# Prompt attention: the order of the score tiles, and the causal mask on VectorE in place of a product

## The chip, the cores and the metric

The kernel runs on one core of a Trainium2 chip. Such a core has TensorE (PE, matrix products into PSUM; its weight loads are listed as PEld), VectorE (DVE), ScalarE (ACT), GpSimd (POOL) and SyncE (SP), which starts transfers. Each follows its own instructions in order, and they wait for each other by semaphores. PSUM has eight banks of 512 float32 columns. The metric is the time of one execution in microseconds of device time.

## The reference, cut to what matters

One layer of a decoder: a prompt of 1024 rows and 8 sequences of 8 new rows, with modulation, a pooling group, attention over 8 heads, an output projection and an MLP, all in float32. The change lies in the attention of the prompt:

```python
def one_block(args):            # one block of 128 queries
    qn_b, qr_b, blk = args
    s = (jnp.einsum('bqhd,bkhd->bhqk', qn_b, k_nope)
         + jnp.einsum('bqhr,bkr->bhqk', qr_b, k_rope)).astype(jnp.float32) * SOFTMAX_SCALE
    qpos = blk * Q_BLOCK + jnp.arange(Q_BLOCK)
    s = jnp.where(qpos[:, None] >= kpos[None, :], s, NEG_INF)
    p = jax.nn.softmax(s, axis=-1).astype(v.dtype)
    return jnp.einsum('bhqk,bkhd->bqhd', p, v)
```

## The kernel before, in words

The stages follow each other: input projection and pooling, attention of the prompt, attention of the new rows against the paged cache, output projection, MLP. Each engine has its own function with the whole order written out by hand.

In prompt attention there are 64 tiles, i = 8 hh + t: head hh, query block t. Tile t has n = 128 (t + 1) key columns. Its way:

- `scores(i)` on TensorE: three products for each half of up to 512 columns (queries and keys are split into a high and a low part), then a product of ident_r and mask_r that adds the causal mask to the last 128 columns (lines 951 and 953). The result lies in two PSUM banks, 4 and 5 for even tiles, 6 and 7 for odd ones.
- `maximum(i)` on VectorE (line 2005): the row maximum over n columns of PSUM.
- `exponentials(i)` on ScalarE (line 1532): exponential of the scores less the maximum, from PSUM into one of three prob buffers, with the row sum.
- `one_over_sum(i)` on VectorE (line 1988), then the scaling of prob on GpSimd (line 617).
- `turn(i)` on TensorE (line 972): transposes of the 128-column blocks of prob, in groups of up to four; the groups alternate between banks 0 and 1. Tiles t of 4 and more have two groups.
- The groups are copied out of PSUM: the first four blocks of a tile with t of 4 and more by ScalarE (`first_four`, line 1516), all others by VectorE (`the_rest`, line 1982).
- `values` on TensorE (line 989): products with the values for four query blocks at once, into bank 2. ScalarE copies its upper half (`out_lo`, line 1524), VectorE adds both (`out_sum`, line 1993).

All engines loop over i in steps. In step i TensorE issues scores(i+2) and then turn(i); ScalarE first_four(i) and then exponentials(i+2); VectorE the_rest(i-1), one_over_sum(i+1), maximum(i+2). Other work is hung on fixed steps t of a head: the queries of the next head are turned in steps 1 and 3 (`turn_q`, line 916, with a split on ScalarE and VectorE, lines 1495 and 1957); the keys of the head after that are made in step 4 (`make_k`, line 932, split in lines 1504 and 1966), not in heads 6 and 7; value products in steps 0, 1 and 5; products for the modulation in steps 6 and 7 (line 387), whose row is copied by ScalarE in step 7 (line 1553) and turned at the start of step 0 of the next head (`mods_back`, line 393). `out_sum` comes last in steps 1 and 5.

Of the kernel before, what the change touches and what calls it, by code (L numbers as in the profile page):

```python
# [140 lines left out]
def build(nc, x_p, x_s, cache_lat, cache_kr, state, table, c_p, c_s, w_mod, b_mod, g_mix, w_in, g_q, w_uq,  # L141
# [36 lines left out]
    def sm(name, shape, dt=F32):  # L178
        n = 4
        for s in shape[1:]:  # L180
            n *= s
        o = small[0]
        small[0] = o + (n + 31) // 32 * 32
        assert small[0] <= X0, (name, small[0] - X0)
        return at(name, shape, dt, o)

    ident = sm("ident", [P, P])
    ident_r = sm("ident_r", [P, P], F32R)
    mask_r = sm("mask_r", [P, P], F32R)
    ones = sm("ones", [P, P])  # L190
    modT = sm("modT", [P, 48, 10])
    vecT = sm("vecT", [P, NV])
# [94 lines left out]
    qT_hi = at("qT_hi", [DQ, 2, TP], F32R, R0 + 74752)  # L287
    qT_lo = at("qT_lo", [DQ, 2, TP], F32R, R0 + 82944)
    qh = at("qh", [P, PT, DQ], F32, R0 + 91136)
    prob = at("prob", [P, 3, TP], F32, X0)  # L290
    o_lo = at("o_lo", [DV, 2, 512], F32, X0 + 12288)
    kT_hi = at("kT_hi", [DQ, 4, TP], F32R, H0)
    kT_lo = at("kT_lo", [DQ, 4, TP], F32R, H0 + 16384)
    silu2 = at("silu2", [P, KD, 32], F32, X0 + 16896)
    wuk_raw = at("wuk_raw", [P, CC, 2 * DN], F32, R0 + 98304)
    wuk_hi = at("wuk_hi", [P, CC, 2 * DN], F32R, R0 + 99328)
    wuk_lo = at("wuk_lo", [P, CC, 2 * DN], F32R, R0 + 96256)
    nmx = at("nmx", [P, 4], F32, X0 + 16384)
    den = at("den", [P, 4], F32, X0 + 16416)
    rden = at("rden", [P, 4], F32, X0 + 16448)  # L300


    qs = at("qs", [TS, H * DQ], F32, X0 + 17920)
# [4 lines left out]
    qr4 = at("qr4", [P, TILES, NB, 64], F32, X0 + 4096)  # L308
    s_sb = at("s_sb", [P, 2, HALF + NS], F32, X0 + 12288)
    oT = at("oT", [P, CC, H, NB, NS], F32, X0 + 28736)  # L310
    latn = at("latn", [P, CC, TS], F32, H0 + 32768)
    o_b = at("o_b", [P, C], F32, X0 + 33344)
    mx5 = at("mx5", [P, 2 * NPAIR + 1], F32, X0 + 34368)
    den5 = at("den5", [P, 2 * NPAIR + 1], F32, X0 + 34432)
# [246 lines left out]
    def _(g):  # L561
# [51 lines left out]
        for i in range(NT):  # L613
            hh, t = i // PT, i % PT
            n = (t + 1) * P
            g.wait_ge(sem("rden"), i + 1)
            g.tensor_scalar(prob[:, i % 3, :n], prob[:, i % 3, :n], rden[:, i % 4:i % 4 + 1], 1.0, ALU.mult, ALU.mult)\  # L617
             .then_inc(sem("p_ready"), 1)
            if t == 0 and hh % 2 == 0 and hh + 2 < H:
                split_wuk(hh // 2 + 1)  # L620
# [79 lines left out]
    def _(pe):  # L700
# [235 lines left out]
        def scores(i):  # L936

            hh, t = i // PT, i % PT
            u = hh % 2
            if t == 0:  # L940
                pe.wait_ge(sem("q_lo"), 2 * hh + 2)
                pe.wait_ge(sem("k_lo"), 4 * (hh // 2) + 4)
                pe.wait_ge(sem("kr_lo"), min(hh, 3) + 1)
            if i >= 2:
                pe.wait_ge(sem("exp"), i - 1)
            n = (t + 1) * P
            at0 = 2048 + 1024 * (i % 2)
            for k0 in range(0, n, 512):
                k1 = min(n, k0 + 512)
                for q, (a, x) in enumerate(products(qT_hi, qT_lo, kT_hi, kT_lo)):  # L950
                    pe.matmul(psa[:, at0 + k0:at0 + k1], a[:, u, t * P:t * P + P], x[:, hh % 4, k0:k1],  # L951
                              start=(q == 0), stop=(q == 2 and k1 < n))
            pe.matmul(psa[:, at0 + n - P:at0 + n], ident_r[:, :], mask_r[:, :], start=False, stop=True)\
              .then_inc(sem("s_mm"), 1)

        def turn(i):

            hh, t = i // PT, i % PT
            pe.wait_ge(sem("p_ready"), i + 1)
            for j0 in range(0, t + 1, 4):  # L960
                group = groups_turned(i) - (t + 1 - j0 + 3) // 4
                out = bank(group % 2)
                if group >= 2:
                    h2, k2 = (group - 2) // 12, (group - 2) % 12
                    if k2 < 4:
                        pe.wait_ge(sem("pt_v"), 8 * h2 + k2 + 1)
                    elif k2 % 2 == 0:
                        pe.wait_ge(sem("pt_a"), 4 * h2 + (k2 - 4) // 2 + 1)
                    else:
                        pe.wait_ge(sem("pt_v"), 8 * h2 + 4 + (k2 - 5) // 2 + 1)  # L970
                for j in range(j0, min(j0 + 4, t + 1)):
                    mm = pe.transpose(out[:, (j - j0) * P:(j - j0) * P + P], prob[:, i % 3, j * P:j * P + P], ident[:, :])  # L972
                mm.then_inc(sem("pt_mm"), 1)

        def values(hh, w, tiles):
# [50 lines left out]
        for m in range(2):  # L1026
            make_k(m)
        make_v(7)
        scores(0)
        scores(1)  # L1030
        for i in range(NT):
            hh, t = i // PT, i % PT
            if t == 0 and hh >= 1:
                mods_back(hh - 1)
                values(hh - 1, 1, range(4))
            if t == 1 and hh >= 1:
                values(hh - 1, 1, range(4, 8))
            if t in (1, 3) and hh + 1 < H:
                turn_q(hh + 1, t // 2)
            if t == 4 and hh + 2 < H:  # L1040
                make_k(hh + 2)
            if t == 5:
                values(hh, 0, range(4))
            if t == 6:
                mods(hh, range(4))
            if t == 7:
                mods(hh, range(4, KD))
            if i + 2 < NT:
                scores(i + 2)
# [286 lines left out]
    def _(act):  # L1336
# [182 lines left out]

        def out_lo(hh, w):  # L1520
            act.wait_ge(sem("pv_mm"), 2 * hh + w + 1)
            if 2 * hh + w >= 2:
                act.wait_ge(sem("o_sum"), 2 * hh + w - 1)
            act.activation(o_lo[:, w, :], bank(2)[DV:P, :], ACT.Copy).then_inc(sem("o_lo_done"), 1)

        def exponentials(i):
            t = i % PT
            n = (t + 1) * P
            act.wait_ge(sem("neg"), i + 1)
            if i >= 3:  # L1530
                act.wait_ge(sem("pt_mm"), groups_turned(i - 3))
            act.activation(prob[:, i % 3, 0:n], psa[:, 2048 + 1024 * (i % 2):2048 + 1024 * (i % 2) + n], ACT.Exp,  # L1532
                           bias=nmx[:, i % 4:i % 4 + 1], accum_out=den[:, i % 4:i % 4 + 1]).then_inc(sem("exp"), 1)

        for w in range(2):
            q_hi(0, w)
        for m in range(2):
            k_hi(m)
        exponentials(0)
        exponentials(1)  # L1540
        for i in range(NT):
            hh, t = i // PT, i % PT
# [12 lines left out]
            if i + 2 < NT:
                exponentials(i + 2)
        for k in range(4):
            act.wait_ge(sem("wukT_mm"), k + 1)
            act.activation(wukT[:, 2 * k:2 * k + 2, :], bank(4 + k)[0:DN, :].rearrange("p (h c) -> p h c", h=2), ACT.Copy)\
# [161 lines left out]
    def _(v):  # L1721
# [3 lines left out]

        v.wait_ge(sem("consts"), 16)
        v.tensor_copy(ident[:, :], cst[:, K_ID:K_ID + P])
        v.tensor_copy(ident_r[:, :], cst[:, K_ID:K_ID + P])
        v.tensor_copy(mask_r[:, :], cst[:, K_MASK:K_MASK + P])
# [253 lines left out]

        def one_over_sum(i):
            v.wait_ge(sem("exp"), i + 1)
            if i >= 4:
                v.wait_ge(sem("p_ready"), i - 3)
            v.reciprocal(rden[:, i % 4:i % 4 + 1], den[:, i % 4:i % 4 + 1]).then_inc(sem("rden"), 1)  # L1988

        def out_sum(hh, w):  # L1990
            v.wait_ge(sem("o_lo_done"), 2 * hh + w + 1)
            u = hh % 2
            tt(cat[u * DV:u * DV + DV, 4 + hh // 2, 512 * w:512 * w + 512], bank(2)[0:DV, :], o_lo[:, w, :], ALU.add)\
                .then_inc(sem("o_sum"), 1)

        def mods_in(hh):
# [3 lines left out]
        def maximum(i):  # L2000
            n = (i % PT + 1) * P
            v.wait_ge(sem("s_mm"), i + 1)
            if i >= 4:
                v.wait_ge(sem("exp"), i - 3)
            v.reduce_max(nmx[:, i % 4:i % 4 + 1], psa[:, 2048 + 1024 * (i % 2):2048 + 1024 * (i % 2) + n], axis=AX_X, negate=True)\  # L2005
             .then_inc(sem("neg"), 1)

        v.wait_ge(sem("lat_out"), 64)
# [8 lines left out]
        tt(latn[:, :, :], latT_hi[:, :, TP:T].bitcast(F32), latT_lo[:, :, TP:T].bitcast(F32), ALU.add).then_inc(sem("latn"), 1)  # L2017
        maximum(0)
        maximum(1)
        one_over_sum(0)  # L2020
        for i in range(NT):
            hh, t = i // PT, i % PT
            if i >= 1:
                the_rest(i - 1)
            if i + 1 < NT:
                one_over_sum(i + 1)
            if t == 0 and hh >= 1:
                mods_in(hh - 1)
            if t in (1, 3) and hh + 1 < H:
                q_lo(hh + 1, t // 2)  # L2030
            if t == 4 and hh + 2 < H:
                k_lo(hh + 2)
            if i + 2 < NT:
                maximum(i + 2)
            if t == 1 and hh >= 1:
                out_sum(hh - 1, 1)
            if t == 5:
# [301 lines left out]
```

## Time and profile before

| | |
|---|---|
| median of 3 runs | 1518.94 us (1517.63 to 1522.5) |
| profiled execution | 1525.56 us, span 1523.8 us |
| TensorE busy | 1484.7 us, 97% of the span |
| VectorE busy | 673.6 us, 44% |
| ScalarE busy | 429.7 us, 28% |
| GpSimd busy | 374.2 us, 25% |
| mean granted clock of TensorE | 0.987 of full speed |

The profile records one execution; its span runs from the first to the last instruction. Matrix products are pipelined and their ends are modelled, so a busy TensorE isn't TensorE at its peak, and the durations of neighbouring products overlap: the distance between their starts says more. The time before an instruction in which its engine was idle is put down to whatever released it last.

### The profile page before, as it was taken

Reading aid. Unit: us, or ns where it says so; the run is one execution under the profiler, and the core shown is the slowest. Engines: PE = TensorE matmul, PEld = TensorE weight load, DVE = VectorE, ACT = ScalarE, POOL = GpSimd, SP = SyncE. Lnnn points to the kernel's source line nnn. Section 1 sums busy time; section 2 is a strip of 40 time slices with the busy share of each in tenths; the row PEclk is TensorE's granted clock in tenths of the full one; section 3 lists DMA queues with packets and bytes.
Section 4 is the critical chain, followed back from the end, with each engine's and each line's share of the span. In section 5 each row is a group of like instructions: output and inputs, shape, how many; then the busy total and the mean of one; then the engine's idle time right before and its main releaser. Section 6 shows DMA issues by size and latency. Waiting matters only on the chain.

```text
span 1523.8 us, 23716 instructions
## 1 busy us (share of the span) xinstructions
PE 1484.7 (97%) x9766; PEld 1332.0 (87%) x9766; DVE 673.6 (44%) x1476; ACT 429.7 (28%) x924; POOL 374.2 (25%) x278
## 2 busy tenths in 40 slices
PE   6999999999999999999999999999999999999998
PEld 4899776666766766699999999999999999999997
DVE  4836666565443343637653233232323323223245
ACT  5421655555333333322230210202102020120244
POOL 0032042222411111421061510605116051150400
PEclk8999999999899999999999999999999999999999
DMA  9611333323724444350020210302103021030103
GB/s 351 228 49 57 107 107 108 125 85 123 277 98 167 153 153 154 119 164 6 23 84 29 70 42 1 110 1 71 41 1 111 1 75 38 6 106 1 42 1 118
DMA packets 92443, 137.18 MB, mean 90 GB/s; under 512 B 13708, under 2 KB 64856, under 8 KB 88104
## 3 DMA queue, kind: packets, MB, share of 16 engines
q1 hardware_dynamic: 82229, 93.37, 18.6%
q0 software_dynamic: 5760, 37.75, 7.0%
q10 hardware_dynamic: 4346, 4.54, 0.9%
q8 instruction: 78, 1.28, 0.3%
q14 instruction: 30, 0.24, 0.1%
HBM read 121.98 MB, written 13.79 MB: 89 GB/s over the span
## 4 chain that ended last, share of the span: by engine, by line
PE 90%; DVE 4%; issue 2%; DMA 2%; ACT 2%; POOL 0%; SPq 0%; DVEq 0%; ACTq 0%
PE psa L1241 25%; PE psa L1255 24%; PE psa L1219 6%; PE psa L1091 4%; PE psa L1118 4%; PE psa L769 3%; PE psa L1158 3%; PE psa L835 3%; PE psa L989 3%; PE psa L951 2%; PE psa L1121 2%; DMA wm<-in_w_mod 2%; PE psa L972 1%; PE psa L850 1%; PE psa L1142 1%
## 5 line engine op out<-in xcount | busy, mean ns | idle before, releaser
L1241 PE MATMUL psa<-hhi,wr 128*128 128x384 f32 (+1 forms) x1536 | 374.5, 326 | 0.0
L1241 PEld LDWEIGHTS psa<-hhi,wr 128*128 128x128 f32 x1536 | 270.8, 188 | 0.1
L1255 PE MATMUL psa<-g_hi,wd_hi 128*128 128x384 f32 (+1 forms) x768 | 251.3, 327 | 0.0
L1241 PE MATMUL psa<-hlo,wr 128*128 128x384 f32 (+1 forms) x768 | 250.3, 326 | 0.0
L1255 PE MATMUL psa<-g_hi,wd_lo 128*128 128x384 f32 (+1 forms) x768 | 250.3, 326 | 0.0
L1255 PE MATMUL psa<-g_lo,wd_hi 128*128 128x384 f32 (+1 forms) x768 | 250.2, 326 | 0.0
L1674 ACT ACTIVATE g_relu<-psa 128x384 f32<-128x384 f32 (+1 forms) x96 | 45.4, 473 | 600.9 <-PE psa L1241 600.9
L2163 DVE SCALAR_TENSOR_TENSOR xT<-psa,modT,xT 128x384 f32<-128x384 f32 (+1 forms) x216 | 123.2, 571 | 191.4 <-PE psa L1255 161.0
L567 POOL TENSOR_SCALAR wr<-wraw 128x1024 fp32r<-128x1024 f32 x34 | 36.4, 1069 | 567.7 <-PE psa L1241 492.9
L2230 DVE TENSOR_TENSOR psa<-psa,g_relu 128x384 f32<-128x384 f32 (+1 forms) x96 | 52.2, 544 | 261.3 <-ACT g_relu L1674 261.3
L1241 PEld LDWEIGHTS psa<-hlo,wr 128*128 128x128 f32 x768 | 144.1, 188 | 0.1
L1255 PEld LDWEIGHTS psa<-g_lo,wd_hi 128*128 128x128 f32 x768 | 144.2, 188 | 0.0
L1255 PEld LDWEIGHTS psa<-g_hi,wd_hi 128*128 128x128 f32 x768 | 144.2, 188 | 0.0
L1255 PEld LDWEIGHTS psa<-g_hi,wd_lo 128*128 128x128 f32 x768 | 144.2, 188 | 0.0
L568 POOL TENSOR_TENSOR wr<-wraw,wr 128x1024 fp32r<-128x1024 f32 x34 | 82.7, 2434 | 2.8
L1578 ACT ACTIVATE kt<-psa 128x512 f32<-128x512 f32 x64 | 37.9, 592 | 144.8 <-PE psa L1091 144.8
L617 POOL TENSOR_SCALAR prob<-prob,rden 128x128 f32<-128x128 f32 (+3 forms) x64 | 47.5, 745 | 126.0 <-DVE rden L1988 125.8
L568 POOL TENSOR_TENSOR wd_lo<-wraw,wd_hi 128x1024 fp32r<-128x1024 f32 x32 | 76.9, 2403 | 2.7
L632 POOL DMA_INDIRECT page<-in_cache_latent,idx x32 | 30.2, 943 | 169.5 <-PE psa L1158 159.5
L1091 PE MATMUL psa<-ident,page 128*128 128x128 f32 x512 | 70.0, 282 | 0.8 <-DVEq L155 0.8
L1091 PEld LDWEIGHTS psa<-ident,page 128*128 128x128 f32 x512 | 58.4, 144 | 11.2 <-issue 10.1
L1532 ACT ACTIVATE prob<-psa,nmx 128x128 f32<-128x128 f32 (+3 forms) x64 | 47.4, 740 | 69.6 <-DVE nmx L2005 68.8
(313 smaller groups left out, 2442.6 us busy)
## 6 DMA issues: line engine op xcount, KB each, us to landing
wmod<-in_w_mod SPq DMA_DIRECT2D x8, 2048.0 KB, 8.5
wraw<-in_w_up SPq DMA_DIRECT2D x32, 512.0 KB, 4.0
wraw<-in_w_down SPq DMA_DIRECT2D x32, 512.0 KB, 3.2
wm<-in_w_mod SPq DMA_DIRECT2D x4, 2048.0 KB, 19.0
x_scr<-xT SPq DMA_DIRECT2D x1, 4352.0 KB, 19.6
wraw<-in_w_out SPq DMA_DIRECT2D x8, 512.0 KB, 5.6
out_y_p<-yst SPq DMA_DIRECT2D x8, 512.0 KB, 2.6
xstage<-in_x_prompt SPq DMA_DIRECT2D x3, 1024.0 KB, 10.6
```

Of the source, the lines that this page charges most:

```text
L568: return g.tensor_tensor(lo, src, hi.bitcast(F32), ALU.subtract)
L617: g.tensor_scalar(prob[:, i % 3, :n], prob[:, i % 3, :n], rden[:, i % 4:i % 4 + 1], 1.0, ALU.mult, ALU.mult)\
L769: mm = pe.matmul(bank(2 * (t % 3) + half)[:n, 0:w1 - w0], x[:, c, t * P:t * P + n], w[:, c, w0:w1], start=(c == 0 and q == 0), stop=(c == ...
L835: mm = pe.matmul(bank(U_BANKS[m][b])[:, :N], w[:, c, :], x[:, c, c0:c0 + N], start=(c == 0 and q == 0), stop=(c == KD - 1 and q == 2))
L1091: mm = pe.transpose(bank(G % 3)[:, j * P:j * P + P], page[:, b % 2, 8 * k + 4 * (i // 2) + j, i % 2 * P:i % 2 * P + P], ident[:, :])
L1118: pe.matmul(bank(4)[64 * h:64 * h + 64, :], q_f[:, c, b, :], kt[:, u, h, c, :], start=(c == 0), stop=False)
L1219: mm = pe.matmul(out[:, :N], w[:, c * P:c * P + P], x[:, c, c0:c0 + N], start=(c == 0 and q == 0), stop=(c == KD - 1 and q == 2))
L1241: mm = pe.matmul(out[:, :N], w[:, c * P:c * P + P], x[:, c, c0:c0 + N], start=(c == 0 and q == 0), stop=(c == KD - 1 and q == 2))
L1255: mm = pe.matmul(out[:, :N], w[:, c, n * P:n * P + P], x[:, c, c0:c0 + N], start=(c == 0 and q == 0), stop=(c == FG - 1 and q == 2))
L1532: act.activation(prob[:, i % 3, 0:n], psa[:, 2048 + 1024 * (i % 2):2048 + 1024 * (i % 2) + n], ACT.Exp, bias=nmx[:, i % 4:i % 4 + 1], accu ...
L2163: v.scalar_tensor_tensor(out=xT[:, n, c0:c0 + N], in0=out[:, 0:N], scalar=modT[:, n + m, 0:1], in1=xT[:, n, c0:c0 + N], op0=ALU.mult, op1= ...
L2230: tt(out, out, g_relu[:, f, c0:c0 + N], ALU.mult).then_inc(sem("g_sq"), 1)
```

## The change

Scores get banks tile by tile: tiles 0 to 3 of a head one bank each (4, 5, 6, 7), tiles 4 and 6 the banks 4 and 5, tiles 5 and 7 the banks 6 and 7. In place of one tile two steps ahead, tiles 4, 5, 6 and 7 of a head are issued in its steps 1, 2, 3 and 4, tiles 0 and 1 of the next head in step 5, its tiles 2 and 3 in step 6, and none in steps 7 and 0; the first four tiles of head 0 come ahead of the loop. Scores, maxima and exponentials follow this table, the reciprocals one step later. Every tile of a head has its own prob buffer, so prob is held back only by the same tile of the head before. The product that adds the mask is gone: VectorE adds the mask to the last 128 columns in PSUM, waits for that addition, and then takes the maximum. The lower output half has one buffer in place of two. The wait for the next queries and keys is split into halves.

```diff
+SCORES_AT = ((), (4,), (5,), (6,), (7,), (8, 9), (10, 11), ())
+SCORE_BANK = (4, 5, 6, 7, 4, 6, 4, 6)
+SCORE_FREE = (-1, -1, 0, 0, 2, 4, 5, 6)
+def scores_at(i):
+    return [j for j in (i - i % PT + k for k in SCORES_AT[i % PT]) if j < NT]
...
-    prob = at("prob", [P, 3, TP], F32, X0)
-    o_lo = at("o_lo", [DV, 2, 512], F32, X0 + 12288)
+    prob_long = at("prob_long", [P, 4, TP], F32, X0)
+    prob_short = [at(f"prob_short{t}", [P, (t + 1) * P], F32, X0 + 25088 + 256 * t * (t + 1)) for t in range(4)]
+    o_lo = at("o_lo", [DV, 512], F32, H0 + 32768)
...
+    def score(i):
+        at0 = 512 * SCORE_BANK[i % PT]
+        return psa[:, at0:at0 + (i % PT + 1) * P]
...
# TensorE
+            if t in (0, 4):
+                pe.wait_ge(sem("q_lo"), 2 * hh + 1 + t // 4)
+                pe.wait_ge(sem("k_lo"), 4 * (hh // 2) + 2 + t // 2)
             if t == 0:
-                pe.wait_ge(sem("q_lo"), 2 * hh + 2)
-                pe.wait_ge(sem("k_lo"), 4 * (hh // 2) + 4)
                 pe.wait_ge(sem("kr_lo"), min(hh, 3) + 1)
-            if i >= 2:
-                pe.wait_ge(sem("exp"), i - 1)
+            if hh or t >= 4:
+                pe.wait_ge(sem("exp"), PT * hh + SCORE_FREE[t])
...
-            pe.matmul(psa[:, at0 + n - P:at0 + n], ident_r[:, :], mask_r[:, :], start=False, stop=True)\
-              .then_inc(sem("s_mm"), 1)
+            mm.then_inc(sem("s_mm"), 1)
...
-        scores(0)
-        scores(1)
+        for j in range(4):
+            scores(j)
...
-            if i + 2 < NT:
-                scores(i + 2)
+            for j in scores_at(i):
+                scores(j)
...
# ScalarE
-            if i >= 3:
-                act.wait_ge(sem("pt_mm"), groups_turned(i - 3))
+            if i >= PT:
+                act.wait_ge(sem("pt_mm"), groups_turned(i - PT))
...
             first_four(i)
-            if i + 2 < NT:
-                exponentials(i + 2)
+            for j in scores_at(i):
+                exponentials(j)
...
# VectorE
         def maximum(i):
             n = (i % PT + 1) * P
             v.wait_ge(sem("s_mm"), i + 1)
...
+            last = score(i)[:, i % PT * P:]
+            chain(tt(last, last, mask[:, :], ALU.add))
+            v.reduce_max(nmx[:, i % 8:i % 8 + 1], score(i), axis=AX_X, negate=True)\
              .then_inc(sem("neg"), 1)
...
-        one_over_sum(0)
+        for j in range(4):
+            one_over_sum(j)
+            if j < 2:
+                maximum(j + 2)
         for i in range(NT):
             hh, t = i // PT, i % PT
             if i >= 1:
                 the_rest(i - 1)
-            if i + 1 < NT:
-                one_over_sum(i + 1)
+            for j in scores_at(i - 1) if i else ():
+                one_over_sum(j)
...
-            if i + 2 < NT:
-                maximum(i + 2)
+            for j in scores_at(i):
+                maximum(j)
             if t == 1 and hh >= 1:
                 out_sum(hh - 1, 1)
```

`chain` makes VectorE wait on its own semaphore until the instruction has ended.

## Rows read from the trace of the kernel before

**Rows 1.** Busy time by stretch, prompt attention, sum over 204.5 to 388 us.
```profile
sum 183.50, PE 175.59 PEld 121.79 DVE 112.95 ACT 99.58 POOL 55.29; mean PE 21.95 PEld 15.22 DVE 14.12 ACT 12.45 POOL 6.91
```

**Rows 2.** Waits of TensorE, 204 to 390 us: us in total, times, longest.
```profile
PE psa L972 <- DVE pt L1982: 3.5, 8, 0.7
```

**Rows 3.** One head in order of time: start, us, engine, line, operation, [idle before].
```profile
295.26 0.96 PE L393 MATMUL psa<-pick,modrow 128*128 128x9 f32 x8
...
298.12 0.44 PE L951 MATMUL psa<-kT_hi,qT_hi 96*128 96x384 f32 x1
...
298.82 0.28 PE L972 MATMUL psa<-ident,prob 128*128 128x128 f32 x1
...
300.46 0.64 PE L916 MATMUL psa<-ident,qh 128*96 128x128 f32 x4
...
302.44 0.68 DVE L2005 TENSOR_REDUCE nmx<-psa 128x1 f32<-128x512 f32 x1
...
303.15 0.69 ACT L1532 ACTIVATE prob<-psa,nmx 128x512 f32<-128x512 f32 x1 [1.35 <-DVE nmx L2005]
...
306.03 0.17 DVE L1988 RECIPROCAL rden<-den 128x1 f32<-128x1 f32 x1 [0.49 <-ACT prob L1532]
...
307.11 0.94 DVE L2005 TENSOR_REDUCE nmx<-psa 128x1 f32<-128x768 f32 x1
...
309.11 0.17 DVE L1988 RECIPROCAL rden<-den 128x1 f32<-128x1 f32 x1 [0.46 <-ACT prob L1532]
...
311.03 1.09 DVE L2005 TENSOR_REDUCE nmx<-psa 128x1 f32<-128x896 f32 x1
...
312.04 0.28 DVE L1982 COPY pt<-psa 128x128 f32<-128x128 f32 x1
...
313.29 0.16 DVE L1988 RECIPROCAL rden<-den 128x1 f32<-128x1 f32 x1 [0.97 <-ACT prob L1532]
...
313.37 1.22 DVE L2005 TENSOR_REDUCE nmx<-psa 128x1 f32<-128x1024 f32 x1
...
314.51 0.67 DVE L1993 TENSOR_TENSOR cat<-psa,o_lo 64x512 f32<-64x512 f32 x1
...
315.11 0.41 DVE L1982 COPY pt<-psa 128x256 f32<-128x256 f32 x1
...
315.86 0.16 DVE L1988 RECIPROCAL rden<-den 128x1 f32<-128x1 f32 x1 [0.35 <-ACT prob L1532]
```

**Rows 4.** The same view, start of the next head.
```profile
317.18 0.60 ACT L1553 ACTIVATE modrow<-psa 128x512 f32<-128x512 f32 x1 [0.45 <-PE psa L387]
...
318.46 0.96 PE L393 MATMUL psa<-pick,modrow 128*128 128x9 f32 x8
```

**Rows 5.** Groups by line and shape, VectorE additions in PSUM: busy, mean | idle before.
```profile
L2233 DVE TENSOR_TENSOR g_lo<-psa,g_hi 128x384 fp32r<-128x384 f32 x64 | 35.7, 557 | 3.9
...
L2160 DVE TENSOR_TENSOR tmp_s<-psa,modT 128x64 f32<-128x64 f32 x72 | 16.1, 224 | 62.7 <-PE psa L1255 56.3 <-PE psa L1219 6.2
...
L2230 DVE TENSOR_TENSOR psa<-psa,g_relu 128x320 f32<-128x320 f32 x32 | 16.0, 499 | 66.3 <-ACT g_relu L1674 66.3
```

**Rows 6.** Chain that ended last, in order of time: the mask product.
```profile
298.92 0.06 PE psa L953
```

**Rows 7.** The same chain, first value products of heads 6 and 7.
```profile
342.68 1.94 PE psa L989 x8
...
364.92 1.94 PE psa L989 x8
```

**Rows 8.** In order of time, head 0: a reduction, the modulation turn at its end.
```profile
211.40 0.82 DVE L2005 TENSOR_REDUCE nmx<-psa 128x1 f32<-128x640 f32 x1
...
225.60 0.96 PE L393 MATMUL psa<-pick,modrow 128*128 128x9 f32 x8
```

**Rows 9.** Busy time by stretch, length, PE, PEld, DVE, ACT, POOL busy, then PEclk.
```profile
205.00:207.00 2.00, 0.68 (x6) 0.53 (x5) 1.51 (x5) 0.91 (x4) 0.79 (x2) 1.00 0.38 144
...
648.00:650.00 2.00, 0.59 (x2) 0.59 (x3) 1.75 (x2) 0.00 (x0) 1.71 (x2) 0.60 0.10 29
```

More of the change, by code:

```diff
@@ L187, in build @@
     ident = sm("ident", [P, P])
-    ident_r = sm("ident_r", [P, P], F32R)
-    mask_r = sm("mask_r", [P, P], F32R)
+    mask = sm("mask", [P, P])
     ones = sm("ones", [P, P])
@@ L297, in build @@
     wuk_lo = at("wuk_lo", [P, CC, 2 * DN], F32R, R0 + 96256)
-    nmx = at("nmx", [P, 4], F32, X0 + 16384)
-    den = at("den", [P, 4], F32, X0 + 16416)
-    rden = at("rden", [P, 4], F32, X0 + 16448)
+    nmx = at("nmx", [P, 8], F32, X0 + 16384)
+    den = at("den", [P, 8], F32, X0 + 16416)
+    rden = at("rden", [P, 8], F32, X0 + 16448)
     qs = at("qs", [TS, H * DQ], F32, X0 + 17920)
@@ L310, in build @@
     oT = at("oT", [P, CC, H, NB, NS], F32, X0 + 28736)
-    latn = at("latn", [P, CC, TS], F32, H0 + 32768)
+    latn = at("latn", [P, CC, TS], F32, gate_at)
     o_b = at("o_b", [P, C], F32, X0 + 33344)
@@ L348, in bank, with prob @@
         return psa[:, 512 * i:512 * i + 512]
+    def prob(i):
+        t = i % PT
+        return prob_short[t][:, :] if t < 4 else prob_long[:, t - 4, 0:(t + 1) * P]
+    def score(i):
+        at0 = 512 * SCORE_BANK[i % PT]
+        return psa[:, at0:at0 + (i % PT + 1) * P]
     block = block_ctx.enter_context(nc.Block())
@@ L616, in _ @@
             g.wait_ge(sem("rden"), i + 1)
-            g.tensor_scalar(prob[:, i % 3, :n], prob[:, i % 3, :n], rden[:, i % 4:i % 4 + 1], 1.0, ALU.mult, ALU.mult)\
+            g.tensor_scalar(prob(i)[:, :n], prob(i)[:, :n], rden[:, i % 8:i % 8 + 1], 1.0, ALU.mult, ALU.mult)\
              .then_inc(sem("p_ready"), 1)
@@ L939, in scores @@
             u = hh % 2
+            if t in (0, 4):
+                pe.wait_ge(sem("q_lo"), 2 * hh + 1 + t // 4)
+                pe.wait_ge(sem("k_lo"), 4 * (hh // 2) + 2 + t // 2)
             if t == 0:
-                pe.wait_ge(sem("q_lo"), 2 * hh + 2)
-                pe.wait_ge(sem("k_lo"), 4 * (hh // 2) + 4)
                 pe.wait_ge(sem("kr_lo"), min(hh, 3) + 1)
-            if i >= 2:
-                pe.wait_ge(sem("exp"), i - 1)
+            if hh or t >= 4:
+                pe.wait_ge(sem("exp"), PT * hh + SCORE_FREE[t])
             n = (t + 1) * P
-            at0 = 2048 + 1024 * (i % 2)
+            out = score(i)
             for k0 in range(0, n, 512):
@@ L950, in scores @@
                 for q, (a, x) in enumerate(products(qT_hi, qT_lo, kT_hi, kT_lo)):
-                    pe.matmul(psa[:, at0 + k0:at0 + k1], a[:, u, t * P:t * P + P], x[:, hh % 4, k0:k1],
-                              start=(q == 0), stop=(q == 2 and k1 < n))
-            pe.matmul(psa[:, at0 + n - P:at0 + n], ident_r[:, :], mask_r[:, :], start=False, stop=True)\
-              .then_inc(sem("s_mm"), 1)
+                    mm = pe.matmul(out[:, k0:k1], a[:, u, t * P:t * P + P], x[:, hh % 4, k0:k1],
+                                   start=(q == 0), stop=(q == 2))
+            mm.then_inc(sem("s_mm"), 1)
         def turn(i):
@@ L971, in turn @@
                 for j in range(j0, min(j0 + 4, t + 1)):
-                    mm = pe.transpose(out[:, (j - j0) * P:(j - j0) * P + P], prob[:, i % 3, j * P:j * P + P], ident[:, :])
+                    mm = pe.transpose(out[:, (j - j0) * P:(j - j0) * P + P], prob(i)[:, j * P:j * P + P], ident[:, :])
                 mm.then_inc(sem("pt_mm"), 1)
@@ L1521, in out_lo @@
             act.wait_ge(sem("pv_mm"), 2 * hh + w + 1)
-            if 2 * hh + w >= 2:
-                act.wait_ge(sem("o_sum"), 2 * hh + w - 1)
-            act.activation(o_lo[:, w, :], bank(2)[DV:P, :], ACT.Copy).then_inc(sem("o_lo_done"), 1)
+            if 2 * hh + w >= 1:
+                act.wait_ge(sem("o_sum"), 2 * hh + w)
+            act.activation(o_lo[:, :], bank(2)[DV:P, :], ACT.Copy).then_inc(sem("o_lo_done"), 1)
         def exponentials(i):
@@ L1529, in exponentials @@
             act.wait_ge(sem("neg"), i + 1)
-            if i >= 3:
-                act.wait_ge(sem("pt_mm"), groups_turned(i - 3))
-            act.activation(prob[:, i % 3, 0:n], psa[:, 2048 + 1024 * (i % 2):2048 + 1024 * (i % 2) + n], ACT.Exp,
-                           bias=nmx[:, i % 4:i % 4 + 1], accum_out=den[:, i % 4:i % 4 + 1]).then_inc(sem("exp"), 1)
+            if i >= PT:
+                act.wait_ge(sem("pt_mm"), groups_turned(i - PT))
+            act.activation(prob(i)[:, 0:n], score(i), ACT.Exp, bias=nmx[:, i % 8:i % 8 + 1],
+                           accum_out=den[:, i % 8:i % 8 + 1]).then_inc(sem("exp"), 1)
         for w in range(2):
@@ L1538, in _ @@
             k_hi(m)
-        exponentials(0)
-        exponentials(1)
+        for j in range(4):
+            exponentials(j)
         for i in range(NT):
@@ L1554, in _ @@
             first_four(i)
-            if i + 2 < NT:
-                exponentials(i + 2)
+            for j in scores_at(i):
+                exponentials(j)
         for k in range(4):
@@ L1727, in _ @@
         v.tensor_copy(ident[:, :], cst[:, K_ID:K_ID + P])
-        v.tensor_copy(ident_r[:, :], cst[:, K_ID:K_ID + P])
-        v.tensor_copy(mask_r[:, :], cst[:, K_MASK:K_MASK + P])
+        v.tensor_copy(mask[:, :], cst[:, K_MASK:K_MASK + P])
         v.tensor_copy(mask_new[:, :], cst[0:NS, K_NEW:K_NEW + 64])
@@ L1985, in one_over_sum @@
             v.wait_ge(sem("exp"), i + 1)
-            if i >= 4:
-                v.wait_ge(sem("p_ready"), i - 3)
-            v.reciprocal(rden[:, i % 4:i % 4 + 1], den[:, i % 4:i % 4 + 1]).then_inc(sem("rden"), 1)
+            if i >= 8:
+                v.wait_ge(sem("p_ready"), i - 7)
+            v.reciprocal(rden[:, i % 8:i % 8 + 1], den[:, i % 8:i % 8 + 1]).then_inc(sem("rden"), 1)
         def out_sum(hh, w):
@@ L1992, in out_sum @@
             u = hh % 2
-            tt(cat[u * DV:u * DV + DV, 4 + hh // 2, 512 * w:512 * w + 512], bank(2)[0:DV, :], o_lo[:, w, :], ALU.add)\
+            tt(cat[u * DV:u * DV + DV, 4 + hh // 2, 512 * w:512 * w + 512], bank(2)[0:DV, :], o_lo[:, :], ALU.add)\
                 .then_inc(sem("o_sum"), 1)
@@ L2002, in maximum @@
             v.wait_ge(sem("s_mm"), i + 1)
-            if i >= 4:
-                v.wait_ge(sem("exp"), i - 3)
-            v.reduce_max(nmx[:, i % 4:i % 4 + 1], psa[:, 2048 + 1024 * (i % 2):2048 + 1024 * (i % 2) + n], axis=AX_X, negate=True)\
+            if i >= 8:
+                v.wait_ge(sem("exp"), i - 7)
+            last = score(i)[:, i % PT * P:]
+            chain(tt(last, last, mask[:, :], ALU.add))
+            v.reduce_max(nmx[:, i % 8:i % 8 + 1], score(i), axis=AX_X, negate=True)\
              .then_inc(sem("neg"), 1)
@@ L2019, in _ @@
         maximum(1)
-        one_over_sum(0)
+        for j in range(4):
+            one_over_sum(j)
+            if j < 2:
+                maximum(j + 2)
         for i in range(NT):
```

## The prediction

> **What bounds the kernel now.** The page comes first: TensorE is busy for 97% of the span, VectorE for 44% (the table above), so a gain must come out of TensorE's work or its idle time, and a loss appears wherever another engine keeps TensorE waiting. The change touches one stage, prompt attention, 204 to 388 us, and the table of busy time by stretch shows that stage alone: TensorE 175.6 of 183.5 us, VectorE 113.0 [rows 1]. So 7.9 us are idle, about 1 us a head. The list of waits of TensorE says for whom: VectorE's copy of turned probabilities, 3.5 us in 8 waits [rows 2]; little else. Then the order of time of one head [rows 3]. Its reader is to see a ring between two engines that run strictly in order: VectorE reduces tile j, ScalarE takes its exponential, VectorE's next reciprocal waits for that, and only behind it stands the reduction of tile j+1. In the long tiles this ring never rests: reduction of tile 5 at 307.11, reciprocal at 309.11, reduction of tile 6 at 311.03, reciprocal at 313.29, reduction of tile 7 at 313.37, reciprocal at 315.86. VectorE is idle for 9 us of 23, but inside the ring, waiting for exponentials. A head takes 23.20 us (318.46 less 295.26) [rows 3, 4].
>
> **What goes.** The 64 mask products. On the chain that ended last one is worth 0.06 us [rows 6]: 3.8 us of TensorE in all, of use only where TensorE sets the pace. The constant ident_r goes with them, and the buffers move; neither has a place on the path.
>
> **What comes.** 64 adds of 128 columns in PSUM on VectorE, each waited for before its reduction. There is no such row. An addition out of PSUM takes 224 ns at 64 columns and 499 ns at 320 [rows 5]; on the line between them 128 columns take 0.29 us. The wait for an own result leaves 3.9 us over 64, 0.06 each [rows 5]. So 0.35 a tile. Bounds: below, 0.22 (64 columns and no wait); above, 0.56 (320 columns and the wait). I take 0.35, since 128 is nearer to 64. They do not fit into VectorE's idle time: each stands in the ring, between two waits.
>
> The Trainium skill (VectorE: DVE Perf Modes, The DRAIN you can't avoid) says that a semaphore after each VectorE instruction costs nothing extra. The row shows 0.06 us behind such a wait [rows 5]. By the page the sum below would be some 3.5 us less, an estimate. The same page advises fewer instructions (Rules for kernel authors), which speaks against this change.
>
> **What moves.** Tiles 4 to 7 are scored, reduced and exponentiated one step earlier, at steps 1 to 4; tiles 0 to 3 of the next head at steps 5 and 6; steps 7 and 0 have none. On VectorE the copy of turned tile i-1 stands first in step i, so behind the reduction of step i-1. Before, that reduction was of tile i+1, now it is of tile i+2. TensorE turns tile i in two groups, into banks 0 and 1, and the second group waits for that copy. This is what becomes late: the scores are ready sooner, but the bank is free one whole ring turn later. Behind that turn on TensorE's queue stand the value products, the modulation products and the next scores. GpSimd's scaling keeps its order and gets its reciprocals earlier than the turns; SP's loads for the next head hang on turns and modulation products as before, so no transfer moves ahead of another.
>
> **One head, walked.** Time 0 is the start of the first turn of queries (300.46) [rows 3]; all durations are from there.
> Tile 4: before, the first reduction of this part began at 1.98 (302.44); ScalarE's output copy and the query split, which set that, stay. So add at 1.98, reduction 2.33 to 3.14 (0.81, between 0.68 at 512 columns and 0.94 at 768). Output sum and a copy follow, 0.67 and 0.41; reciprocal 4.22, next add 0.08 later, 4.30.
> Tile 5: 0.35 and 0.94 to 5.59; reciprocal 1.06 later (308.05 to 309.11), 6.65. The second query split takes 1.08 (306.03 to 307.11).
> Tile 6: add 7.73, reduction's end 9.17 (0.35 and 1.09), reciprocal 1.17 later, 10.34. The key split takes 1.92 (309.11 to 311.03).
> Tile 7: add 12.26, reduction's end 13.83 (0.35 and 1.22). Only now the copy of tile 4, 0.28, free at 14.03. TensorE gets to the second group of tile 5 at about 12.5 and waits 1.5 us. Reciprocal 1.27 after the reduction, 15.10.
> Tiles 8 and 9: reductions of 0.29 and 0.42 (on the line of the others) with two adds end at 16.59; output sum and copy, then two reciprocals, to 17.64. Tiles 10 and 11: 0.55, 0.68 and two adds, end 19.57. The copy of tile 6 (0.54) frees a bank at 20.05; the exponential of tile 11 (0.69) and the modulation row (0.60) [rows 3, 4] end on ScalarE at 20.9. At 20.95 the next head's modulation turn begins; from there to its turn of queries TensorE needs 2.86 and 1.64 (295.26 to 298.12, 298.82 to 300.46), 4.50, with no scores between.
> Period 25.45, against 23.20: **2.25 us more a head**. TensorE's own work shrinks by 0.5 a head, yet its idle time grows from 1 to nearly 4.
>
> **The sum.** Heads 1 to 5 are such heads: 11.25. Head 0 gets four tiles ahead of its loop in place of two: I put tile 4's add at about 211.2, where its reduction stood at 211.40 [rows 8]; from there 18.97 less 0.13 (no output sum) brings the modulation turn to 230.0, against 225.60 [rows 8]: 4.4. It pays for tiles of the next head, which the last head gets back. Head 6 has no key split (1.92 falls to 0.08): 23.6 against 22.24 (342.68 to 364.92) [rows 7], 1.4. Head 7 has neither split and only four tiles: 0, with up to 1.5 more possible. Together 17. The profiled execution took 1525.56 us (span 1523.8), so 1542.6 profiled; it lies 6.6 above the median of the runs, so **1536 us** there. With the add at its lower bound, 59 adds on the path make it 7.4 less, 1528.5; at the upper bound 12.4 more, 1548.5.
>
> **Rivals.** 0.3% is 4.6 us, about what this kernel's measurement can tell from no change.
> *TensorE sets the pace and the early scores close its gaps* (faster). It would win the 3.8 us of products and the 7.9 us of idle time [rows 1, 6]: 1507. For it: TensorE has 22 of 23 us in work. Against: the waits to be closed are for VectorE, which gets more to do. It decides once ring and turn together take less than 23.2 us a head, 2.25 less than I find. Chance 0.10.
> *The adds fall into VectorE's idle time* (same). 14.1 and 2.8 of 23 us would fit; then only the products are won, and a little is lost at the copies: 1515 to 1520. Against: that idle time is the ring's. Chance 0.12.
> *The clock falls too.* With more idle time TensorE's granted clock might drop to the lower level. It stayed at 1.00 in a stretch at the stage's start with 0.68 of 2 us busy, and fell to 0.60 (between the levels of 2.4 GHz, 1.00, and 1.2 GHz, 0.50) in one with 0.59 of 2 [rows 9]. Waits of 1.5 us each look too short; if it fell, part would hide in TensorE's waits, and perhaps 1.5 a head would be added: 1548. Chance 0.08.
>
> My forecast has 0.70. Slower by over 0.3%: 0.78; within: 0.12; faster: 0.10. The range runs from the upper part of the second rival to beyond the add's upper bound, 1518 to 1550; the forecast's own is 1528 to 1549.
>
> **What would show it.** Right: heads of about 25.5 us, by the distance between modulation turns; adds of about 0.29 us; TensorE's waits for the copy of turned probabilities up from 3.5 to over 15 us, longest before tile 5's second group; scores never waited for; prompt stage some 17 us longer and all else unchanged. Wrong, if the copies come before the long reductions, if the adds take under 0.2 us, or if TensorE's gaps lie elsewhere than at the turns.

## The result, and the profile after

| | before | after |
|---|---|---|
| median of 3 runs | 1518.94 us | 1538.09 us (1534.59 to 1539.08) |
| profiled execution, span | 1525.56 us, 1523.8 us | 1534.59 us, 1532.8 us |
| TensorE busy, share of the span | 1484.7 us, 97% | 1479.8 us, 97% |
| VectorE busy, share of the span | 673.6 us, 44% | 691.5 us, 45% |

The ratio is 1.0104, with a 95% interval of 1.0058 to 1.0149. The change made the kernel slower by about 1%: 19.2 us by the medians, where 17 were forecast; the interval reaches from 8.8 to 22.6 us.

The two profiled executions lie only 9.0 us apart in their spans, and TensorE's clock fell at different places in them. The cost of the change is therefore read from its own stage, by the starts of the modulation turns (the first work of each head). After:

```profile
228.13 1.06 PE L413 MATMUL psa<-pick,modrow 128*128 128x9 f32 x8 [0.18 <-ACT modrow L1573]
...
303.61 1.06 PE L413 MATMUL psa<-pick,modrow 128*128 128x9 f32 x8 [0.17 <-ACT modrow L1573]
...
354.12 0.61 PE L413 MATMUL psa<-pick,modrow 128*128 128x9 f32 x4 [0.18 <-ACT modrow L1573]
```

Five heads take 354.12 less 228.13, so 25.20 us each. Before, the same five take 341.68 less 225.60, so 23.22 each (the one of [rows 3, 4] 23.20). All starts of the two kernels, from the same view (the distance to the start before it in brackets):

| turn | before | after |
|---|---|---|
| 1 | 225.60 | 228.13 |
| 2 | 248.82 (23.22) | 253.34 (25.21) |
| 3 | 272.02 (23.20) | 278.41 (25.07) |
| 4 | 295.26 (23.24) | 303.61 (25.20) |
| 5 | 318.46 (23.20) | 328.91 (25.30) |
| 6 | 341.68 (23.22) | 354.12 (25.21) |
| 7 | 363.92 (22.24) | 377.33 (23.21) |
| 8 | 386.98 (23.06) | 400.82 (23.49) |

The stage, from VectorE's first instruction on a score to the last turn, takes 386.98 less 205.71, 181.27 us, before, and 400.82 less 204.39, 196.43 us, after: 15.2 us more. The rest of the span gives back 6.1: the stage starts 1.3 us earlier, and what follows its last turn takes 4.8 us less. At both places the profile of before has a fall of the clock that the one of after lacks; that these falls are the whole reason is not shown. Busy time by stretch, before (the columns are those of [rows 9]):

```profile
184.00:186.00 2.00, 2.00 (x10) 2.00 (x9) 1.24 (x2) 0.73 (x2) 0.00 (x0) 0.55 0.82 223
...
396.00:402.00 6.00, 5.18 (x25) 5.00 (x25) 1.71 (x3) 1.19 (x2) 2.87 (x4) 0.50 0.91 346
```

The same view after:

```profile
184.00:186.00 2.00, 2.00 (x12) 1.91 (x12) 1.03 (x1) 1.36 (x3) 0.00 (x0) 1.00 0.66 171
...
206.00:208.00 2.00, 1.66 (x7) 1.53 (x8) 1.55 (x5) 1.39 (x5) 1.92 (x5) 0.50 0.03 9
208.00:210.00 2.00, 2.00 (x9) 1.81 (x8) 1.48 (x5) 0.81 (x3) 1.18 (x2) 0.50 0.00 0
...
390.00:404.00 14.00, 12.29 (x90) 7.15 (x92) 7.83 (x15) 6.95 (x14) 6.08 (x6) 1.00 0.46 171
```

The last column but two is the granted clock. The profiled execution of before ran at 0.55 ahead of the stage and at 0.50 just behind it; that of after had 1.00 at both places and 0.50 in head 0. The profiled execution of before also lay 6.6 us above its median and that of after 3.5 below, so the medians differ by more than the profiles.

The new addition, from the groups by line and shape over the stage, and TensorE's waits from 204 to 410 us (us in total, times, longest):

```profile
L2025 DVE TENSOR_TENSOR psa<-psa,mask 128x128 f32<-128x128 f32 x64 | 18.5, 290 | 2.7 <-PE psa L972 2.3
```

```profile
PE psa L992 <- DVE pt L2001: 11.8, 22, 1.2
PE psa L936 <- DVE cat L2012: 3.4, 6, 0.7
PE psa L992 <- POOL prob_short L637: 2.5, 1, 2.5
PE psa L972 <- ACT prob_long L1552: 1.5, 3, 0.5
```

The addition takes 0.29 us. The wait for VectorE's copy of turned probabilities has grown from 3.5 us [rows 2] to 11.8; that for free score banks is small. One head in order of time answers to [rows 3], now with an addition ahead of each reduction:

```profile
308.16 0.64 PE L936 MATMUL psa<-ident,qh 128*96 128x128 f32 x4
...
310.14 0.28 DVE L2025 TENSOR_TENSOR psa<-psa,mask 128x128 f32<-128x128 f32 x1
310.46 0.82 DVE L2026 TENSOR_REDUCE nmx<-psa 128x1 f32<-128x640 f32 x1
...
312.44 0.28 DVE L2025 TENSOR_TENSOR psa<-psa,mask 128x128 f32<-128x128 f32 x1
312.75 0.96 DVE L2026 TENSOR_REDUCE nmx<-psa 128x1 f32<-128x768 f32 x1
313.63 0.55 DVE L2001 COPY pt<-psa 128x384 f32<-128x384 f32 x1
314.77 0.16 DVE L2007 RECIPROCAL rden<-den 128x1 f32<-128x1 f32 x1 [0.59 <-ACT prob_long L1552]
315.25 0.69 DVE L1976 SCALAR_TENSOR_TENSOR qT_lo<-psa,qT_hi 96x512 fp32r<-96x512 f32 x1 [0.32 <-ACT qT_hi L1515]
315.86 0.28 DVE L2025 TENSOR_TENSOR psa<-psa,mask 128x128 f32<-128x128 f32 x1
316.18 1.09 DVE L2026 TENSOR_REDUCE nmx<-psa 128x1 f32<-128x896 f32 x1
...
320.35 0.30 DVE L2025 TENSOR_TENSOR psa<-psa,mask 128x128 f32<-128x128 f32 x1
320.69 1.23 DVE L2026 TENSOR_REDUCE nmx<-psa 128x1 f32<-128x1024 f32 x1
321.83 0.28 DVE L2001 COPY pt<-psa 128x128 f32<-128x128 f32 x1
322.17 0.44 PE L992 MATMUL psa<-ident,prob_long 128*128 128x128 f32 x2 [1.15 <-DVE pt L2001]
323.19 0.16 DVE L2007 RECIPROCAL rden<-den 128x1 f32<-128x1 f32 x1 [1.08 <-ACT prob_long L1552]
```

The reader is to see that in these lines VectorE is idle ahead of the reciprocals, waiting for ScalarE's exponentials, and once, for 0.32 us, ahead of a split, for ScalarE's part of it. Each addition stands behind a reciprocal or a split and ahead of the reduction that the next exponential needs. None lies in the idle time.

### The profile page after: what moved, and what is told of

Read it like the earlier page. It is cut to its first block, busy times and chain, and to the rows that moved or that the text cites. A ratio compares the mean times of both kernels' runs of the same rounds, so it can differ in the third digit from the quotient of the medians.

```text
span 1532.8 us, 23647 instructions
## 1 busy us (share of the span) xinstructions
PE 1479.8 (97%) x9702; PEld 1323.1 (86%) x9702; DVE 691.5 (45%) x1539; ACT 428.6 (28%) x924; POOL 373.7 (24%) x278
## 4 chain that ended last, share of the span: by engine, by line
PE 87%; DVE 5%; issue 3%; ACT 2%; DMA 2%; SPq 0%; DVEq 0%; POOL 0%; ACTq 0%; POOLq 0%
PE psa L1261 25%; PE psa L1275 24%; PE psa L1239 6%; PE psa L1111 4%; PE psa L1138 4%; PE psa L789 4%; PE psa L1178 3%; PE psa L855 3%; PE psa L1141 2%; PE psa L1009 2%; DMA wm<-in_w_mod 2%; PE psa L972 1%; DVE nmx L2026 1%; PE psa L870 1%; PE psa L1162 1%
## 5 line engine op out<-in xcount | busy, mean ns | idle before, releaser
L2087 DVE COPY kt<-psa 128x512 f32<-128x512 f32 x64 | 44.3, 692 | 42.0 <-PE psa L1111 41.9
L1138 PE MATMUL psa<-kt,q_f 128*64 128x512 f32 x256 | 62.0, 605 | 0.0
## 6 DMA issues: line engine op xcount, KB each, us to landing
x_scr<-xT SPq DMA_DIRECT2D x1, 4352.0 KB, 19.2
```

The costliest lines, as they stand in the source:

```text
L1138: pe.matmul(bank(4)[64 * h:64 * h + 64, :], q_f[:, c, b, :], kt[:, u, h, c, :], start=(c == 0), stop=False)
```

## The experiments

Two theories stood. By the ring theory the additions lengthen the ring of reduction, exponential and reciprocal, whatever the order of the tiles. By its rivals the new order (the late copies) costs the time, or the additions fall into idle time. The runs of before beside these kernels had a median of 1520.74 us with the first four and 1518.57 us with the others. "Head" is the mean distance of modulation turns over heads 1 to 5, from one profiled execution; it is 23.22 before and 25.20 in the changed kernel.

| kernel | median, us | ratio (95%) | head, us |
|---|---|---|---|
| new order, mask as a product | 1520.55 | 1.0007 (0.9992 to 1.0021) | 23.02 |
| old order, mask added | 1531.04 | 1.0078 (1.0057 to 1.0099) | 24.88 |
| copy ahead of the reductions | 1555.73 | 1.0225 (1.0199 to 1.0251) | 28.12 |
| additions in the idle time | 1521.53 | 1.0014 (0.9998 to 1.0031) | 23.48 |
| additions twice | 1556.71 | 1.0248 (1.0210 to 1.0287) | 28.13 |
| additions early, splits late | 1514.25 | 0.9967 (0.9950 to 0.9984) | 22.24 |
| new order, product, splits late | 1517.65 | 0.9984 (0.9966 to 1.0001) | 22.39 |
| before, splits late | 1514.91 | 0.9966 (0.9949 to 0.9983) | 22.42 |

**The order alone.** The new order stays, and the mask is a product again.

```diff
-                                   start=(q == 0), stop=(q == 2))
-            mm.then_inc(sem("s_mm"), 1)
+                                   start=(q == 0), stop=(q == 2 and k1 < n))
+            pe.matmul(out[:, n - P:n], ident_r[:, :], mask_r[:, :], start=False, stop=True).then_inc(sem("s_mm"), 1)
...
-            chain(tt(last, last, mask[:, :], ALU.add))
```

> The changed order and banks, but the causal mask again added by TensorE's product; VectorE adds nothing. Ring theory (the adds and the long reductions stand in one ring of reduction, exponential and reciprocal, which sets a head's 25.2 us): a head loses 8 adds of about 0.33, so 22.5 to 22.9 us, the whole run 1519 to 1524 us, within 0.4% of before. Rival, the order (the copy of turned probabilities behind a longer reduction) is what costs: heads stay at 24.5 to 25.2 us, 1533 to 1538 us.

It measured 1520.55 us, no different from before, with heads of 23.02, a little above the range given. TensorE's waits for the copy are back at the size of [rows 2]:

```profile
PE psa L993 <- DVE pt L2003: 2.7, 6, 0.6
```

The order that puts these copies behind longer reductions costs nothing as long as the reductions are on time. As the cause, the late copies fall.

**The additions alone.** The order is that of before, with the product replaced by the addition.

```diff
...
+            at0 = 2048 + 1024 * (i % 2)
+            last = psa[:, at0 + n - P:at0 + n]
+            chain(tt(last, last, mask[:, :], ALU.add))
             v.reduce_max(nmx[:, i % 4:i % 4 + 1], ...
```

> The order and banks of before, but the mask added by VectorE as in the change. Ring theory: the adds of tiles 3 to 7 come in series before the copies that TensorE waits for, 1.6 to 2.2 us a head, so 24.7 to 25.3 us a head and 1529 to 1534 us. Rival, the adds fall into VectorE's idle time and only the new order costs: heads of 23.0 to 23.4 us, 1515 to 1520 us.

Heads are 24.88, 1.66 more than before, and the kernel takes 1531.04 us. Most of the loss comes from the additions alone, where no score and no reciprocal has been moved: by the stage, 12.5 of the 15.2 us (398.44 less 204.64 is 193.80). The order alone takes no longer there than before (384.18 less 203.78, 180.40), so the remaining 2.7 come only when both are together. TensorE's waits show that the loss then turns up at several places:

```profile
PE psa L970 <- DVE pt L1979: 8.6, 18, 1.1
PE psa L915 <- DVE cat L1990: 5.2, 6, 0.9
PE psa L950 <- ACT prob L1530: 3.0, 4, 1.8
```

So which wait of TensorE grows says where it meets the ring, not what lengthened it.

**The additions twice.** The changed kernel, with a second addition of the mask behind the first, each waited for (the mask is then added twice).

```diff
             chain(tt(last, last, mask[:, :], ALU.add))
+            chain(tt(last, last, mask[:, :], ALU.add))
```

> The changed kernel with a second addition of the mask behind the first, waited for as well (scores that are masked get the mask twice). Ring theory: each of 8 adds a head lies in the ring, so 8 times 0.33, 2.5 to 2.7 us more a head than the change's 25.2, 27.7 to 27.9 us, and 17 to 20 us more in all, 1554 to 1558 us. Rival, VectorE's idle time takes some of it: under half of that, below 1547 us.

Heads 1 to 3 take 27.87, 27.73 and 27.87, 2.6 more than after's 25.20; 8 additions of 0.33 are 2.64. Every further addition shows in full. Head 4 takes 29.32, at a mean granted clock of 0.88, so here falls of the clock may have reached the period; heads 1 and 5 took 27.87 at 0.94. TensorE's waits for the copy grow with it:

```profile
PE psa L992 <- DVE pt L2001: 23.0, 25, 1.5
```

**The copy first.** In the changed kernel the copy of turned tile i, which stood first in step i+1, goes ahead of the reductions of step i.

```diff
-            if i >= 1:
-                the_rest(i - 1)
             for j in scores_at(i - 1) if i else ():
                 one_over_sum(j)
...
+            the_rest(i)
             for j in scores_at(i):
                 maximum(j)
```

> The changed kernel, but VectorE copies turned tile i in step i ahead of that step's reductions, not behind them. Ring theory: TensorE's waits for copies fall from 11.8 to under 5 us, but the copies of tiles 1 to 4 now stand in the ring, where they had filled the wait for an exponential: 25.2 to 26.2 us a head, 1537 to 1544 us. Rival, TensorE's waits for the banks are themselves the loss: about 1.5 us less a head, 1526 to 1530 us.

The rival, by which early copies give time back, falls; but the ring theory's own number was too low, too: 1555.73 us against at most 1544. TensorE's waits, and VectorE in order of time:

```profile
PE psa L972 <- ACT prob_long L1552: 13.9, 16, 1.3
PE psa L413 <- ACT modrow L1573: 12.3, 7, 1.9
```

```profile
269.99 0.17 DVE L2007 RECIPROCAL rden<-den 128x1 f32<-128x1 f32 x1 [0.24 <-ACT prob_long L1552]
270.07 0.54 DVE L2001 COPY pt<-psa 128x384 f32<-128x384 f32 x1
270.52 0.29 DVE L2025 TENSOR_TENSOR psa<-psa,mask 128x128 f32<-128x128 f32 x1
270.85 0.96 DVE L2026 TENSOR_REDUCE nmx<-psa 128x1 f32<-128x768 f32 x1
272.86 0.16 DVE L2007 RECIPROCAL rden<-den 128x1 f32<-128x1 f32 x1 [1.06 <-ACT prob_long L1552]
```

The waits for the copy are gone, and others of more than twice their size stand in their place. In the changed kernel the copy at 313.63 ran while VectorE had to wait for the exponential anyway (it leaves 0.59 of idle time ahead of the reciprocal). Here the copy stands between reciprocal and addition, where nothing hides it. Heads 2 to 4 took 27.04, 27.22 and 27.03 at a granted clock of 1.00 (261 to 342 us), 1.9 more than after. Heads 1 and 5, 28.88 and 30.43, hold stretches at lower clocks (0.83 from 230 to 240 us, 0.56 from 342 to 346), in the middle of the stage, where the changed kernel had 1.00 from 215 to 384 us.

**The additions in the idle time.** The same additions, issued apart from the reduction, ahead of the reciprocal's wait; the reduction waits for its addition's count.

```diff
...
+            for j in scores_at(i) if t != 1 else ():
+                add_mask(j)
             for j in scores_at(i - 1) if i else ():
                 one_over_sum(j)
...
+            for j in scores_at(i) if t == 1 else ():
+                add_mask(j)
             for j in scores_at(i):
                 maximum(j)
```

> The changed kernel, but VectorE adds the mask to a step's tiles before it waits for the reciprocal of the step before (tile 4 apart), so that the adds of tiles 5 to 9 fill the wait for an exponential. Ring theory: 5 adds of 0.33 leave the ring, 23.3 to 23.8 us a head, 1525 to 1529 us. Rival, VectorE's amount of work or the order costs: no change, 1535 to 1539 us.

Heads are 23.48, within the range given; the total, 1521.53 us, came out somewhat better than expected and is within the measurement's reach of before. The number of additions and their durations are the same as in the changed kernel; only their place differs. That gives 1.72 of the 1.98 us a head back.

**The splits late.** On top of that, VectorE's second query split and its key split, which stand in the same place of the ring, are moved one step on, behind the copy and ahead of the reciprocal's wait.

```diff
                 the_rest(i - 1)
+            if t == 4 and hh + 1 < H:
+                q_lo(hh + 1, 1)
+            if t == 5 and hh + 2 < H:
+                k_lo(hh + 2)
...
-            if t in (1, 3) and hh + 1 < H:
-                q_lo(hh + 1, t // 2)
-            if t == 4 and hh + 2 < H:
-                k_lo(hh + 2)
+            if t == 1 and hh + 1 < H:
+                q_lo(hh + 1, 0)
```

> The early adds of the run before, and VectorE's second query split and its key split moved one step later, behind the copies of tiles 3 and 4, where they fill the wait for an exponential. Ring theory: 2 to 2.4 us leave a ring of 23.4 us, so that TensorE's own 21 us set the pace: heads of 21.2 to 22.0 us, 1509 to 1514 us, faster than both kernels. Rival, a head is at TensorE's pace already at 23.4: no change, 1520 to 1523 us.

It took 1514.25 us, 0.33% less than before, with heads of 22.24; both are a little more than expected. VectorE in order of time:

```profile
305.40 0.29 DVE L2024 TENSOR_TENSOR psa<-psa,mask 128x128 f32<-128x128 f32 x1
306.08 0.16 DVE L2007 RECIPROCAL rden<-den 128x1 f32<-128x1 f32 x1 [0.39 <-ACT prob_long L1552]
306.16 1.09 DVE L2032 TENSOR_REDUCE nmx<-psa 128x1 f32<-128x896 f32 x1
```

From the reciprocal to the reduction of the tile with 896 columns it is 0.08 us, where the changed kernel took 1.41 (314.77 to 316.18).

Two more kernels ask what this gain owes to the change: the same move of the splits in the new order with the product,

> The changed order with the mask as a product, and the two splits moved one step later in the same way. Ring theory: the ring of 23.0 us falls under TensorE's 21.6 us with the products: heads of 21.6 to 22.3 us, 1512 to 1516 us, some 3 us behind the run with early adds, which has no products. Rival: no change from 1520 us.

and in the kernel before.

> The kernel before, with nothing but the two splits moved one step later on VectorE. Ring theory: TensorE waits for about 1 us a head there, and its work is 22.2: heads of 22.3 to 22.8 us, 1515 to 1518 us, so that the new order is worth a little only when the ring is short. Rival, the new order alone makes the gain of the two runs above: 1519 to 1521 us here.

The first took 1517.65 us, less of a gain than expected and not clear of none. The second took 1514.91 us, as good as the version with the additions (1514.25, their intervals overlap). So the gain is that of the moved splits; neither the early scores nor the spared products show in the total. In the kernel before with late splits TensorE hardly waits for the ring any more:

```profile
PE psa L916 <- DVE cat L1993: 1.8, 6, 0.4
PE psa L951 <- ACT prob L1532: 1.3, 1, 1.3
...
PE psa L972 <- DVE pt L1982: 0.2, 1, 0.2
```

At 22.4 us a head it is close to TensorE's own pace. The mask products that the version with additions spares there (0.5 a head by [rows 6]) bring its head only to 22.24, with 3.4 us left in waits for the output sum, and its head 0 ends 3.2 us later (228.28 against 225.06), at a lower granted clock: 0.69 from 205 to 215 us, where the other has 1.00.

## Why the prediction was right

The direction and the mechanism held, and the size nearly: 1536 forecast, 1538.09 measured. That the total came so near is in part luck. The stage, where all of the forecast's 17 us were to arise, grew by 15.2; the other 4 of the medians' 19.2 lie elsewhere or in the spread of three runs each, and no run tells which. For the profiled execution 1542.6 was forecast and 1534.59 measured, since the two profiles part by 6.1 us outside the stage. By the forecast's own steps:

| step | forecast | measured |
|---|---|---|
| addition | 0.29 | 0.29 |
| addition and wait | 0.35 | 0.32 |
| heads 1 to 5, each | +2.25 | +1.98 |
| head 0 | +4.4 | +3.85 |
| head 6 | +1.4 | +1.0 |
| head 7 | 0 | +0.4 |
| stage | +17 | +15.2 |
| TensorE waits for the copy | over 15 us | 11.8 us |
| longest of them | 1.5 us | 1.15 us |
| waits for scores | none | 2.3 us, of VectorE's additions |

Addition and wait are read from the start of an addition to that of its reduction, 0.32 in the mean of all 64 and 0.31 to 0.34 in the lines shown (310.14 to 310.46, 312.44 to 312.75, 320.35 to 320.69). Head 0 is read from VectorE's first instruction on a score to the first turn: 225.60 less 205.71 is 19.89 before, 228.13 less 204.39 is 23.74 after; counted from the start of the span, its end moved by 2.5 only (225.60 to 228.13, where 230.0 was forecast), since the stage began earlier. The lines of [rows 5] are products and a subtraction, not additions; the duration read off between them, 0.29, held all the same.

**TensorE's own work.** The prediction had it shrink by 0.5 a head and TensorE's idle time grow from 1 to nearly 4. Over heads 1 to 5, before and after:

```profile
225.60:341.68 116.08, 112.19 (x712) 77.54 (x711) 71.87 (x155) 63.49 (x136) 31.87 (x44) 1.00 0.34 111
...
228.13:354.12 125.99, 112.46 (x671) 72.85 (x671) 82.45 (x196) 62.76 (x136) 31.76 (x45) 1.00 0.31 102
```

The busy time did not shrink (112.19 and 112.46, with modelled ends), and the idle time grew from 0.8 to 2.7 us a head. The period, which the ring sets, did not depend on this term.

**The walk of one head.** Measured from the turn of queries (308.16): the additions of tiles 5, 6 and 7 came at 4.28, 7.70 and 12.19, forecast 4.30, 7.73 and 12.26; the reciprocals behind tiles 5 and 7 at 6.61 and 15.03, forecast 6.65 and 15.10. The next head began at 20.75, forecast 20.95. Here the ring could be walked from single durations to 1% over 20 us. With 4.55 in place of 4.50 from the modulation turn to the turn of queries, this head takes 25.30 against 25.45; the mean of the five is 25.20.

**The additions stand in the ring, not in idle time.** Shown from both sides: moved into the idle time, they cost 0.27 a head in place of 1.98; with a second one behind each, a head takes another 2.6. The rival of no change had counted VectorE's idle time rightly, but its condition, a place in it, needs the other order of instructions.

**The late copies.** The prediction told them as a part of the walk: tile 4's copy late, TensorE waiting for it. It is late (321.83, and TensorE waits 1.15 us), but with the product in place of the addition the same order has waits of 2.7 us and the time of before. The wait is where the lost time is seen. The forecast of over 15 us was mis-sized, and the total didn't hang on it: the period was set by the ring.

**TensorE sets the pace.** The rival gave 1507 and named its point: ring and turn together under 23.2 us a head. The additions early and the splits late bring the head to 22.24, and the time falls under before, but only to 1514.25. The condition was right, and its price was too high: not all of TensorE's idle time closes.

**The clock.** Its rival would have cost 1.5 us a head. In the changed kernel the clock stayed at 1.00 from 215 to 384 us; it fell in head 0, at the very place whose row [rows 9] the prediction had read as a sign that it holds: 1.00 from 205 to 207 us before, 0.50 from 206 to 212 after, behind a longer wait.

**The rule weighed.** The row before had left 0.06 us behind a wait for an own result. The rows after show the reduction starting 0.03 to 0.04 us behind the end of the waited addition (310.42 to 310.46, 312.72 to 312.75), about half of the forecast's. By the Trainium skill (VectorE: DVE Perf Modes, The DRAIN you can't avoid) a semaphore behind each instruction costs nothing extra. No run here has the same pair without the wait, which the reduction needs, so the rule is not tested.

What is left open: why the new order with late splits (1517.65) gains less than the old one (1514.91). The heads 1 to 5 are alike, 22.39 and 22.42, but head 0 is not: from VectorE's first instruction on a score to the first turn it takes 22.41 (202.79 to 225.20) against 19.14 (205.92 to 225.06), and head 7 gives back only 0.8 of that (22.26 against 23.05). So the new order's stage takes 178.21 against 175.87, 2.3 us more, near the 2.7 of the medians. In the profile an earlier start of the stage hides this; its span is longer (1516.1 against 1513.1) because of another place, from the first `hhi,wr` product to the first `hhi,wo_mid` (16.40 us, 634.70 to 651.10, against 11.31, 636.72 to 648.03). TensorE waited there for VectorE, and behind that wait the clock fell, in the new order alone:

```profile
641.72 0.69 PE L1240 MATMUL psa<-hhi,wr 128*128 128x384 f32 x1 [1.84 <-DVE hlo L2171]
...
641.00:648.00 7.00, 6.28 (x21) 6.29 (x22) 2.33 (x5) 0.00 (x0) 3.85 (x3) 0.51 0.50 141
...
641.00:648.00 7.00, 6.48 (x64) 6.14 (x63) 1.97 (x5) 0.00 (x0) 6.11 (x4) 1.00 0.53 148
```

No run shows head 0 apart from the clock, so the cause stays open.

## What to carry to other kernels

When engines that run in order hand a tile back and forth, find the ring first: idle time inside it is no room for new work unless the work is issued ahead of the wait that makes it. A small instruction behind the wait and ahead of what the other engine needs is paid on every tile (eight of 0.32 us cost 1.98 a head here, a second eight another 2.6), whereas the same instruction ahead of the wait costs little (0.27). Before adding one, look at what already stands in that place: moving two splits out of it made the kernel before 0.34% faster, and neither the change's order nor its additions on top of that gained anything clear of noise. The wait that grows most on the bounding engine shows where it meets the ring, so test a cause by moving the suspect alone.

## What the runs showed of the hardware

TensorE's clock fell to 0.50 at the start of the stage in the changed kernel. Its four tiles ahead of the loop leave TensorE idle in one piece:

```profile
206.34 0.47 PE L992 MATMUL psa<-ident,prob_short 128*128 128x128 f32 x1 [2.54 <-POOL prob_short L637]
```

Behind it the granted clock is 0.50, the lower level, from 206 to 212 us (shown above), though TensorE is busy throughout from 208 us on. In the eight experiments' profiles and the two others the same place shows a wait of 1.31 or 1.32 us and a clock that stays at 1.00 (before, and before with late splits), or a wait of 1.75 to 3.15 us and a clock that falls for some us (all others; over 205 to 215 us 0.66 in after, 0.83 with the order alone). Ten profiles of one place show that much and no rule. In the changed kernel head 0 came out no longer than forecast (+3.85 against +4.4) in spite of the fall, which fits a head set by the ring and not by TensorE; no run shows it apart.

Falls of the clock also differ from one execution to the next: the 29 runs of before beside the last four kernels have mean granted clocks from 0.988 to 0.995 and times from 1514.37 to 1525.65 us. One profile against one profile therefore showed 9.0 us where the medians differ by 19.2; the distance of like points inside a stretch at one clock was the better measure.
